# Sample caches cast from DRAM to DRAM during the prompt stage, and turned x kept in SBUF for the gates

**Profiler page.** One profiled execution on the slowest core, in us unless ns is written; L12 is line 12 of the kernel. 1 busy time (PEld: TensorE's weight loads), 2 busy tenths in 40 slices (PEclk: granted clock), 3 DMA queues, 4 the chain that ended last, 5 costly groups with the idle time before them and its releaser, 6 DMA issues. The chain is left out here.

```text
span 1469.5 us, 25392 instructions; the slowest of 8 cores (1452.9 to 1469.5 us)
## 1 busy us (share of the span) xinstructions
PE 1149.0 (78%) x7522; PEld 586.8 (40%) x7522; DVE 683.5 (47%) x1373; ACT 620.1 (42%) x1212; POOL 454.7 (31%) x696
## 2 busy tenths in 40 slices
PE   3789988888727611795959588469999999989997
PEld 2457644444323311342424243334444444444443
DVE  0346567777632200133242425326666666626665
ACT  1457536666612301235352534435555555521111
POOL 2424445555464432115152432522222212000000
PEclk9989999999759655696979889679999999999999
DMA  9985643233299996933030100165657444024331
GB/s 147 142 147 142 162 119 64 62 66 64 60 111 127 140 147 138 176 49 115 0 116 0 65 30 15 44 73 62 76 69 86 47 42 41 5 82 143 115 115 58
DMA packets 187030, 127.16 MB, mean 87 GB/s; under 512 B 107878, under 2 KB 168530, under 8 KB 186834
## 3 DMA queue, kind: packets, MB, share of 16 engines
q0 software_dynamic: 111120, 64.70, 32.8%
q1 hardware_dynamic: 75778, 60.85, 15.6%
HBM read 141.09 MB, written 28.10 MB: 115 GB/s over the span
## 5 line engine op out<-in xcount | busy, mean ns | idle before, releaser
L1575 PE MATMUL psum<-arena 128*128 128x512 bf16 (+1 forms) x1760 | 316.8, 343 | 0.0
L1575 PEld LDWEIGHTS psum<-arena 128*128 128x128 bf16 x1760 | 148.7, 98 | 168.0 <-issue 3.2
L569 PE MATMUL psum<-arena 128*128 128x512 bf16 (+3 forms) x952 | 209.8, 358 | 6.7 <-ACT arena L667 4.8
L1592 PE MATMUL psum<-arena 128*128 128x512 bf16 (+1 forms) x748 | 164.9, 384 | 4.3 <-DVE arena L1672 3.3
L1684 DVE SCALAR_TENSOR_TENSOR arena<-arena 128x512 f32<-128x512 f32 x88 | 66.1, 751 | 128.0 <-ACT arena L1647 119.9
L569 PEld LDWEIGHTS psum<-arena 128*128 128x128 bf16 (+1 forms) x952 | 95.0, 117 | 74.8 <-issue 24.0
L1398 DVE TENSOR_TENSOR arena<-psum,arena 128x512 f32<-128x512 f32 (+1 forms) x80 | 44.5, 593 | 169.6 <-PE psum L1296 163.6
L661 ACT ACTIVATE arena<-psum,arena 128x256 bf16<-128x256 f32 (+1 forms) x320 | 117.0, 460 | 5.3 <-DVE arena L788 5.3
L1592 PEld LDWEIGHTS psum<-arena 128*128 128x128 bf16 (+1 forms) x748 | 74.2, 99 | 94.0 <-issue 8.9
L788 DVE TENSOR_REDUCE arena<-psum 128x2 f32<-128x512 f32 (+1 forms) x160 | 90.4, 607 | 39.6 <-PE psum L619 39.0
L1639 ACT COPY arena<-psum 128x512 f32<-128x512 f32 x88 | 51.6, 587 | 123.8 <-PE psum L1575 100.1
(11 more groups left out here) (199 smaller groups left out, 1700.4 us busy)
## 6 DMA issues: line engine op xcount, KB each, us to landing
arena<-cb POOLq DMA_DIRECT2D x64, 256.0 KB, 12.7
arena<-wup POOLq DMA_DIRECT2D x44, 256.0 KB, 5.1
arena<-xp SPq DMA_DIRECT2D x16, 512.0 KB, 3.8
h_scr<-arena POOLq DMA_DIRECT2D x16, 512.0 KB, 3.0
arena<-h_scr SPq DMA_DIRECT2D x16, 512.0 KB, 4.1
y_p<-arena SPq DMA_DIRECT2D x16, 512.0 KB, 2.9
arena<-wdn POOLq DMA_DIRECT2D x11, 512.0 KB, 8.0
cb_p<-arena SPq DMA_DIRECT2D x21, 256.0 KB, 2.4
```

Of the source, the lines that this page charges most:

```text
L569: ins = pe.matmul(bank(pc["i"] % 2, pc["n"], 0, 0, pc["ntok"]), pc["x"](kc), pc["W"][:, kc, pc["c0"]:pc["c0"] + pc["n"]], start=(kc == 0), ...
L1575: ins = pe.matmul(bank(2 * (c % 4) + part, TT_), wu[j % 3][:, kc, part * 128:(part + 1) * 128], hTv[:, kc, t0:t0 + TT_], start=(kc == 0), ...
L1592: ins = pe.matmul(bank(b0 + hf, 512, 0, 0, n), gT[:, j, s0:s0 + n], Wd[:, j, hf * 512:(hf + 1) * 512], start=(j == 0), stop=(j == NJ - 1))
```

**Timings so far.**

| | us |
|---|---|
| time, median of 3 runs (lowest to highest) | 1469.27 (1463.2 to 1597.73) |
| time of the profiled execution | 1471.02 |
| span of its slowest core (all cores 1452.9 to 1469.5) | 1469.5 |
| busy: TensorE, VectorE, ScalarE, GpSimd | 1149.0, 683.5, 620.1, 454.7 |

**Task.**

```python
def _sample_mixer(x, cache_a, caches_b, ...):
    qa, ka, va, qb, kb, vb, ga, gb = _project(x, w_in)        # 4 new tokens of each sequence, then rotary
    k_all, v_all = concat(cache_a[k], ka), concat(cache_a[v], va)
    p = _sink_softmax(where(mask, qa @ k_all.T * SCALE, NEG), sink)
    oa = p @ v_all
    for g, ((win, dil), cache) in enumerate(zip(((128, 1), (512, 4), (2048, 16)), caches_b)):
        idx = rows of the cache at distance 0, dil, 2*dil, ... < win from each query
        p, lse = _softmax_lse(qb[g] @ concat(cache[k], kb[g])[idx].T * SCALE)
        outs.append(p @ concat(cache[v], vb[g])[idx]); lses.append(lse)
    ob = _combine_groups(outs, lses)
    return _merge(oa, ob, ga, gb, w_br_a, w_br_b, w_o)

def _merge(oa, ob, ga, gb, w_br_a, w_br_b, w_o):              # ga, gb = x @ W_g
    m = sigmoid(ga) * (oa @ w_br_a) + sigmoid(gb) * (ob @ w_br_b)
    return m @ w_o

h = layernorm(ALPHA * x + mix)                                # then the gated convolutional FFN
```

**Change tried.** The value halves of all four caches and the key halves of two of them (without 8 sequences of the first) are cast by DMAs from DRAM to bf16 tensors in DRAM, 58 in all, issued by GpSimd in steps 15 to 55 of the prompt stage. From step 38 on GpSimd also loads the other keys to SBUF (two whole caches and 8 sequences) and spreads the sample's queries, into buffers of prompt weights that are no longer needed. The sample stage then reads the bf16 copies by SyncE's queue, with rings of 16 key buffers and 10 value pairs. The prompt stage's turned x stays in SBUF, and the gates read it there; h, turned, overwrites it tile by tile.

```diff
+    K.kv_scr = {nm: [nc.dram_tensor("%s_%s" % (nm, w), [NS, 128, 4, 256], BF16).ap() for w in ("k", "v")] for nm in ("cb2", "cb3")}
+    K.v_a = nc.dram_tensor("ca_v", [NS, 128, 128], BF16).ap()
+    K.v_0 = nc.dram_tensor("cb1_v", [NS, 128, 256], BF16).ap()
+    K.qch = [0, 1, 2, 3, 4, 5, 9, 10, 13, 14]
...
+    A.at(8 * NT * 2)
+    K.Qsp = A.alloc([10, NS, 32], BF16)
+    K.Qd = A.alloc([10, 128], BF16)
+    K.KA = A.alloc([NS, 128], BF16)
+    K.K0 = A.alloc([NS, 256], BF16)
+    K.Kd = [A.alloc([4, 256], BF16) for _ in range(8)]
+    assert A.off <= end_d
...
+            casts = [("cb2", n, 0) for n in range(8, NS)] + [("cb3", n, 0) for n in range(NS)] + [("cb2", n, 1) for n in range(NS)] + [("cb3", n, 1) for n in range(NS)]
+            NCAST = len(casts) + 2
+
+            def cast_next(x):
+                if x < 2:
+                    src, dst = (I["ca"][:, :, 128:256], K.v_a) if x == 0 else (I["cb1"][:, :, 256:512], K.v_0)
+                    pool.dma_start(out=dst, in_=src).then_inc(d_kv, 16)
+                    return
+                nm, n, v = casts[x - 2]
+                pool.dma_start(out=K.kv_scr[nm][v][n], in_=I[nm][n].rearrange("(m r) c -> m r c", r=4 if nm == "cb2" else 16)[:, 0:4, 256 * v:256 * v + 256]).then_inc(d_kv, 16)
+
+            def prepare(x):
+                if x == 0:
+                    pool.wait_ge(p_pj, max(pc["i"] for pc in pieces if pc.get("W") is wD) + 1)
+                    pool.wait_ge(p_pv, 32)
+                    pool.wait_ge(p_s, 64)
+                    pool.dma_start(out=K.KA[:, :, :], in_=I["ca"].rearrange("n m c -> m n c")[:, :, 0:128]).then_inc(d_pre, 16)
+                elif x == 1:
+                    pool.dma_start(out=K.K0[:, :, :], in_=I["cb1"].rearrange("n m c -> m n c")[:, :, 0:256]).then_inc(d_pre, 16)
+                elif x < 10:
+                    pool.dma_start(out=K.Kd[x - 2][:, :, :], in_=I["cb2"][x - 2].rearrange("(m r) c -> m r c", r=4)[:, 0:4, 0:256]).then_inc(d_pre, 16)
+                elif x < 15:
+                    pool.memset(K.Qsp[:, 2 * (x - 10):2 * (x - 10) + 2, :, :], 0.0).then_inc(o_qz, 1)
+                elif x == 15:
+                    pool.wait_ge(d_hv, 16)
+                elif x < 26:
+                    pc_ = x - 16
+                    if x == 16:
+                        pool.wait_ge(o_qz, 5)
+                        for q in range(4):
+                            pool.wait_ge(d_q[q], 16 * ((n_sample_r + 3 - q) // 4))
+                    for j in range(2):
+                        pool.tensor_tensor(out=K.Qd[:, pc_, :].rearrange("p (g k j t) -> p g k j t", k=4, j=2, t=4)[:, :, :, j, :],
+                                           in0=QS[:, K.qch[pc_], :].rearrange("p (k g t) -> p g k t", g=4, t=4),
+                                           in1=halves[:, 0, j:j + 1].unsqueeze(2).unsqueeze(3).to_broadcast([128, 4, 4, 4]), op=MUL).then_inc(o_qd, 1)
+                elif x < 36:
+                    pc_ = x - 26
+                    if x == 26:
+                        pool.wait_ge(o_qd, 20)
+                    base = K.Qsp[:, pc_, 0:4, 0:8]
+                    spread = bass.AP(tensor=base.tensor, offset=base.offset, ap=[base.ap[0], [32, 4], [136, 4], [1, 8]])
+                    pool.tensor_copy(out=spread, in_=K.Qd[:, pc_, :].rearrange("p (g k x) -> p g k x", k=4, x=8)).then_inc(o_qd, 1)
...
+                if 15 <= s < STEP_S2:
+                    cast_next(2 * (s - 15))
+                    cast_next(2 * (s - 15) + 1)
+                elif s >= STEP_S2 and 34 + s - STEP_S2 < NCAST:
+                    cast_next(34 + s - STEP_S2)
+                if s >= STEP_N + 1:
+                    prepare(s - STEP_N - 1)
...
+    KR, VR = 16, 10
+    KA, K0, Qsp, Qd = K.KA, K.K0, K.Qsp, K.Qd
+    A.at(8 * NT * 2 + 25088 + 8 * 2048)
+    Kd = K.Kd + [A.alloc([4, 256], BF16) for _ in range(KR - 8)]
...
+            def load_k(i):
+                if i >= KR:
+                    sp.wait_ge(p_sc, U_0 + i - KR + 1)
+                sp.dma_start(out=Kd[i % KR][:, :, :], in_=K.kv_scr["cb2" if i < NS else "cb3"][0][i % NS]).then_inc(d_kd[i % KR], 16)
+
+            for i in range(8, 24):
+                load_k(i)
+            sp.dma_start(out=VA[:, :, :], in_=K.v_a.rearrange("n m c -> m n c")).then_inc(d_va, 16)
+            sp.dma_start(out=V0[:, :, :], in_=K.v_0.rearrange("n m c -> m n c")).then_inc(d_v0, 16)
+
+            def load_v(n):
+                if n >= VR:
+                    sp.wait_ge(p_pv, n - VR + 1)
+                for gi, nm in enumerate(("cb2", "cb3")):
+                    sp.dma_start(out=Vd[n % VR][:, gi, :, :], in_=K.kv_scr[nm][1][n]).then_inc(d_vd[n % VR], 16)
+
+            for i in range(24, 2 * NS):
+                load_k(i)
+                if i % 2:
+                    load_v((i - 25) // 2)
+            for n in range(4, NS):
+                load_v(n)
+
         @block.gpsimd
         def _(pool):
-            pool.dma_start(out=KA[:, :, :], in_=I["ca"].rearrange("n m c -> m n c")[:, :, 0:128]).then_inc(d_ka, 16)
-            pool.dma_start(out=K0[:, :, :], in_=I["cb1"].rearrange("n m c -> m n c")[:, :, 0:256]).then_inc(d_k0, 16)
...
-            pool.memset(Qsp[:, :, :, :], 0.0)
-            pool.memset(Qd[:, :, :], 0.0).then_inc(o_qz, 1)
-
-            def load_k(i):
-
-                if i >= KR:
-                    pool.wait_ge(p_sc, U_0 + i - KR + 1)
-                src = I["cb2"] if i < NS else I["cb3"]
...
-            for n in range(NS):
-                if n >= VR:
-                    pool.wait_ge(p_pv, n - VR + 1)
-                for gi, (src, r_) in enumerate(((I["cb2"], 4), (I["cb3"], 16))):
-                    pool.dma_start(out=Vd[n % VR][:, gi, :, :], in_=src[n].rearrange("(m r) c -> m r c", r=r_)[:, 0:4, 256:512]).then_inc(d_vd[n % VR], 16)
...
-            def x_tr(qs):
-                for q in qs:
-                    n = subs[q][2]
-                    pe.wait_ge(a_xb, q + 1)
-                    if q >= 2:
-                        pe.wait_ge(a_x3, q - 1)
-                    if subs[q][0] >= 1:
-                        pe.wait_ge(v_gt, 16 * subs[q][0])
-                    for kc in range(8):
-                        ins = pe.transpose(bank_bf(6 + q % 2)[:, kc * 128:kc * 128 + n], xb3[q % 2][0:n, 0, kc * 128:(kc + 1) * 128], idb[0:n, 0:n])
-                    ins.then_inc(p_x3, 1)
...
-            x_tr(of_tile[0])
             for ti, (t0, TT_) in enumerate(tiles):
-                pe.wait_ge(a_x3, of_tile[ti][-1] + 1)
...
-                        ins = pe.matmul(bank(bga, TT_), Wg[:, kc, f * 128:(f + 1) * 128], xTt[:, kc, 0:TT_], start=(kc == 0), stop=(kc == 7))
+                        ins = pe.matmul(bank(bga, TT_), Wg[:, kc, f * 128:(f + 1) * 128], hT[:, kc, t0:t0 + TT_], start=(kc == 0), stop=(kc == 7))
...
-                if ti + 1 < NTI:
-                    x_tr(early(ti + 1))
...
-            def x_T(qs):
-                for q in qs:
-                    ti, s0, n = subs[q]
-                    c0 = s0 - tiles[ti][0]
-                    act.wait_ge(d_xs[q % 6], 16 * (q // 6 + 1))
-                    if q >= 2:
-                        act.wait_ge(p_x3, q - 1)
-                    act.copy(out=xb3[q % 2][0:n, 0, :], in_=xs6[q % 6][0:n, 0, :]).then_inc(a_xb, 1)
-                    act.wait_ge(p_x3, q + 1)
-                    if ti >= 1:
-                        act.wait_ge(p_g, 32 * ti)
-                    act.copy(out=xTt[:, 0:8, c0:c0 + n], in_=bank_bf(6 + q % 2).rearrange("p (a b) -> p a b", b=128)[:, :, 0:n]).then_inc(a_x3, 1)
...
-                    dve.wait_ge(a_xb, q + 1)
+                    dve.wait_ge(d_xs[q % 6], 16 * (q // 6 + 1))
...
```

More of the change, by code:

```diff
@@ L86, in _consts @@
     return dict(ident=np.eye(128, dtype=np.float32), maskr=np.ascontiguousarray(maskr),
-                smb=np.ascontiguousarray(smb), rope=_rope_tables())
+                smb=np.ascontiguousarray(smb), rope=_rope_tables(), halves=np.kron(np.eye(2), np.ones((64, 1))).astype(np.float32))
 def _prep_weights(w_in, w_br_a, conv_w, conv_b, ln):
@@ L111 @@
     ("convw", [128, NJ, 3]), ("convb", [128, NJ]), ("ln", [4, D]), ("lncol", [128, 4, 8]), ("sinkb", [1, 8]),
-    ("ident", [128, 128]), ("maskr", [128, 3, 128]), ("smb", [128, 768]), ("sinkr", [128, 4]), ("rope", [128, 49, 2, 96]),
+    ("ident", [128, 128]), ("maskr", [128, 3, 128]), ("smb", [128, 768]), ("sinkr", [128, 4]), ("rope", [128, 49, 2, 96]), ("halves", [128, 2]),
 ]
@@ L175, in proj_attn @@
     wD = A.alloc([8, 1536], BF16)
+    QKD = A.alloc([4, ND, 128], BF16)
+    VD = A.alloc([ND, 260], BF16)
+    end_d = A.off
     wN = A.alloc([8, 1536], BF16)
@@ L178, in proj_attn @@
     ropeS = A.alloc([1, 192], F32)
-    QKD = A.alloc([4, ND, 128], BF16)
-    VD = A.alloc([ND, 260], BF16)
     VN = A.alloc([4, 390], BF16)
@@ L201, in proj_attn @@
     sinkb = A.alloc([1, 8], F32)
+    halves = A.alloc([1, 2], F32)
     nsinkb = A.alloc([1, 8], F32)
@@ L348, in proj_attn @@
     NU_ = len(slots_out)
```

(43 more changed lines are left out.)

**Estimate beforehand.** The prediction took the sample stage to be bound by its cache loads and TensorE to idle between gate tiles. From 1469 us it took 69 (sample) and 40 (gates), added 12 (prompt stage): 1372 us, range 1338 to 1410.

**Outcome.** Faster: a run takes 0.81% less time than it did.

| | before | after |
|---|---|---|
| time, median of 10 runs, us | 1470.37 | 1456.99 (1451.79 to 1462.9) |
| ratio of the times, 95% interval | | 0.9919 [0.9893, 0.9944] |
| profiled execution's span of the slowest core, us | 1469.5 | 1453.5 |

A forecast was written before the change was run, and what follows sets the result against it.

The forecast's parts named there:

- The sample stage, forecast 69 us shorter: Sample attention: bound by its cache loads, about 161 us; with keys in SBUF and bf16 loads 92 us, 69 less.
- The 92 us: Sample stage after the change: 56 loads, 73 to 86 us, partly behind keys and softmax, with about 5 us of barrier.
- The gates, forecast 40 us shorter: Between gate tiles: without the late x transposes the next gates start sooner; three boundaries and a weaker one give 40 us.
- three times 12 and a weaker one: Gate tile boundaries: 9 us from earlier gates, some 3 us more before the output projection; with a weaker boundary, 40 us.
- the charge of 12 us on the prompt stage: Prompt stage: GpSimd's casts and preparation add about 1.5 us to many steps, casts fill the DMA engines; 12 us lost.
- The counter-case in the prediction: Prompt steps 15 to 55: casts back up, GpSimd stalls, twice 125 us, about 1485 us; chance of slower 0.02.

**Why the prediction was wrong.**

**The main cause of the outcome.** The change takes 75 us off the sample stage and 36 us off the gates, as forecast, and gives 95 us of these 111 back in the prompt stage. There the transfers of the 58 casts and of ten loads of keys ahead of time (preloads) run beside the stage's own stores, row writes and transposes, so that these land late and the compute engines wait for them. With 52 of the casts cut to an eighth of their bytes, and everything that GpSimd issues and prepares left in place, the prompt stage lost 28 us instead of 95 and the kernel took 1388.6 us instead of 1457.0.

**The sample stage, forecast 69 us shorter, was 75 us shorter.** The reason given, that it was bound by its cache loads, holds: with the casts done ahead, TensorE's waits for keys and values fell from 74.5 us to 1.1, and the stage from 161.0 to 86.4 us. That the size came so near is in part luck. The 92 us were added up from loads of 73 to 86 us at 170 to 200 GB/s, but the loads no longer bound the stage: from 542 to 562 us the DMA engines moved 336 GB/s, and TensorE was busy for 62.6 of the 86.4 us, at a granted clock of 0.76.

**The gates, forecast 40 us shorter, were 36 us shorter.** Between the first two tiles the time from the last norm to the next gates fell from 13.7 to 6.8 us, 7 us where 9 were forecast. From gates to gates the tiles became 6.6, 12.3, 11.7 and 2.5 us shorter, where three times 12 and a weaker one were forecast, and the first gates start 3.2 us earlier. With this part of the change alone the kernel took 1438.3 us (ratio 0.980), so the gain is its own.

**The step that failed: the charge of 12 us on the prompt stage.** The forecast looked at GpSimd's issuing time, about 1.5 us a step, and at a DMA share of 0.36 in one window (240 to 260 us), and let the casts fill the idle rest. It was mis-sized by 83 us: the charge was 95. The price stood in the trace before. The same loads had kept the DMA engines at a share of 1.09 for the 161 us of the sample stage, some 175 us of all 16; that is the work that was moved. The steps with casts were put at 125 us, and the window looked at is not like them: from 131 to 205 us, 20 steps to most of which two casts each were given, the share before was already 0.60 and TensorE busy for 71.75 of 73.8 us. There 50 of the 95 us were lost. Between 118 and 350 us the share went from 0.44 to 1.32 with the change, and over the whole execution a store of the stage landed in 8.9 us (median) instead of 2.4, a row write in 10.0 instead of 2.4; ScalarE waited 80.6 us on stores where it had waited 3.4.

The Trainium skill, DMA: Bandwidth & Descriptors, section "Queues, rings and completion order", says that each DMA engine takes turns between the queues that have work for it, a packet at a time. The landing of SyncE's stores between 118 and 350 us, 2.8 us without casts beside them and 9.3 with, agrees with that; no run here shows the turns themselves.

**What the runs rule out.** GpSimd's issuing is not it: with the same number of issues and an eighth of the bytes, 20 steps in which nearly all casts were cut took 76 us, as before the change (74), where the changed kernel takes 124. A fixed delay for each cast in flight is not it: with one cast per step instead of two the kernel took 1421.4 us, and the prompt stage lost 59 us instead of 95; 16 of these in the 20 steps with dense transfers of the stage's own, while from 260 to 340 us, where these are thin, TensorE still did 560 of 584 matmuls. The lower clock is not a cause of its own: in the 20 steps it was 1.00 before, 0.85 with the change, and 1.00 again with the casts cut. The three store buffers are not it: with six the kernel took 1456.0 us, and waits on transposes and row writes, 65 us each, stood in place of those on stores.

**The counter-case in the prediction** was that the casts back up, GpSimd is held in issuing them, the steps with casts take twice the 125 us put down for them, and the kernel some 1485 us. The length nearly came, 244 us from the first cast to the last (117.8 to 361.7 us). The wait was mostly another: GpSimd stood 16.1 us ahead of one cast and 7.3 us in all ahead of five others, which went away with the bytes (0.2 us), but 63.1 us for the stage's own stores. How much of the 95 us the 23 us of standing ahead of casts make was not measured apart.

**What stays open.** A count over the whole stage of the time that the DMA engines need gave a prompt stage of 420 to 440 us for one cast per step, and it was 466; the sum alone does not give the loss, and what else goes into it (how dense the transfers are at each step, or something not looked at) was not tried. Whether the engines, their packets or the memory behind them is the limit was not measured. Nor was it tried whether the last 28 us go away if the preloads and the two largest casts are cut as well.

**To carry to other kernels.**

Moving DMA work from a stage that is bound by it into one that is bound by compute paid here only at the rate at which that stage had DMA time to spare, step by step: multiply the share of the stage that it leaves by its length, and compare it with what the share leaves free in the very steps that it goes to. Look there at what waits for a landing (rings of store buffers, row writes, transposes), for that is what slows first. And time the parts of a change apart: here the kept x alone (ratio 0.980) beats both parts together (0.992), and both parts with the casts at one per step beat either (0.968).

**What the runs showed of the hardware.**

- Transfers issued by SyncE take several times as long to land beside a dense stream of GpSimd's casts: between 118 and 350 us of the trace 2.8 us became 9.3 for a 256 KB store, and 14.9 where six could be in flight.
- A cast from DRAM to DRAM was not dear as such: GpSimd's queue moved 111120 packets in both kernels, for 32.8% of 16 engines' span of 1469.5 us before (482 us) and 35.3% of 1453.5 us after (513 us).
- GpSimd can stand ahead of a cast with nothing in the profile that it waits for: 16.1 us in the changed kernel, 24.9 us with six store buffers, 0.2 us with the casts cut to an eighth. That its own DMA queue holds it would fit, and is not shown.
- A mean DMA share above 1 over a window does not tell what a stage loses: with one cast per step it was 1.10 from 260 to 340 us, and TensorE ran 96% of the matmuls of before (560 against 584); it was 1.13 from 142.7 to 232.6 us, and the steps there took 89.9 us instead of 73.8.
